# A new home for a staged weight part, and another order of block loads, between a mixer and its experts

**Profiler page.** One profiled execution on the slowest core, in us unless ns is written; L12 is line 12 of the kernel. 1 busy time (PEld: TensorE's weight loads), 2 busy tenths in 40 slices (PEclk: granted clock), 3 DMA queues, 4 the chain that ended last, 5 costly groups with the idle time before them and its releaser, 6 DMA issues.

```text
span 1176.0 us, 20192 instructions
## 1 busy us (share of the span) xinstructions
PE 1028.1 (87%) x8177; PEld 808.9 (69%) x8177; DVE 505.4 (43%) x979; ACT 381.2 (32%) x571; POOL 427.2 (36%) x192
## 2 busy tenths in 40 slices
PE   8999999999999999999999989976766766767686
PEld 6999999999999999797989788342322322323232
DVE  4347966601146886766854633121111111111113
ACT  5554354444457656334243434110000000000002
POOL 6767778888876775142031371000000000000000
PEclk9999999999999999999999999998888888888888
DMA  7644546566655544115220977999999999999995
GB/s 249 218 136 146 172 135 181 179 185 191 181 177 179 180 144 142 38 37 215 85 77 22 362 303 294 356 426 428 428 428 428 428 428 428 428 428 428 428 423 224
DMA packets 43570, 304.75 MB, mean 259 GB/s; under 512 B 5093, under 2 KB 5477, under 8 KB 30441
## 3 DMA queue, kind: packets, MB, share of 16 engines
q1 hardware_dynamic: 43208, 303.21, 68.3%
q10 hardware_dynamic: 288, 0.52, 0.1%
HBM read 302.67 MB, written 1.05 MB: 258 GB/s over the span
## 4 chain that ended last, share of the span: by engine, by line
PE 57%; DMA 26%; DVE 9%; issue 2%; POOL 2%; SPq 2%; ACT 2%; DVEq 0%; ACTq 0%; POOLq 0%
DMA arena<-gate_up 24%; PE bank L481 11%; PE bank L483 11%; PE bank L482 11%; PE bank L1351 7%; PE bank L859 5%; PE bank L1372 3%; DMA weights<-front 1%; PE bank L823 1%; DVE arena L2078 1%; POOL rounded L2903 1%; DMA arena<-down 1%; SPq L2988 1%; PE bank L1094 1%; PE bank L1073 1%
## 5 line engine op out<-in xcount | busy, mean ns | idle before, releaser
L2903 POOL TENSOR_TENSOR rounded<-weights,rounded 128x1024 fp32r<-128x1024 f32 x152 | 370.1, 2462 | 159.8 <-ACT rounded L1437 150.5
L481 PE MATMUL bank<-rounded 128*128 128x256 f32 (+2 forms) x776 | 219.4, 283 | 2.8 <-POOL rounded L2903 2.0
L482 PE MATMUL bank<-rounded 128*128 128x256 f32 (+2 forms) x776 | 216.5, 279 | 0.0
L483 PE MATMUL bank<-rounded 128*128 128x256 f32 (+2 forms) x776 | 216.4, 279 | 0.0
L1437 ACT ACTIVATE rounded<-weights 128x1024 fp32r<-128x1024 f32 x146 | 147.2, 1052 | 83.1 <-PE bank L483 52.0
L481 PE MATMUL bank<-rounded,rounded 128*128 128x256 f32 (+3 forms) x552 | 159.9, 290 | 2.3 <-DVEq L2333 0.7
L483 PE MATMUL bank<-rounded,rounded 128*128 128x256 f32 (+3 forms) x552 | 157.5, 285 | 0.0
L482 PE MATMUL bank<-rounded,rounded 128*128 128x256 f32 (+3 forms) x552 | 157.4, 285 | 0.0
L481 PEld LDWEIGHTS bank<-rounded 128*128 128x128 f32 (+1 forms) x776 | 145.4, 187 | 5.2 <-POOL rounded L2903 2.7
L483 PEld LDWEIGHTS bank<-rounded 128*128 128x128 f32 (+1 forms) x776 | 145.5, 188 | 0.0
L482 PEld LDWEIGHTS bank<-rounded 128*128 128x128 f32 (+1 forms) x776 | 145.2, 187 | 0.3 <-issue 0.2
(11 more groups left out here) (462 smaller groups left out, 1458.4 us busy)
## 6 DMA issues: line engine op xcount, KB each, us to landing
weights<-front SPq DMA_DIRECT2D x165, 512.0 KB, 4.3
arena<-down SPq DMA_DIRECT2D x31, 2048.0 KB, 21.8
weights<-gate_up SPq DMA_DIRECT2D x28, 2048.0 KB, 34.1
arena<-gate_up SPq DMA_DIRECT2D x28, 2048.0 KB, 33.6
weights<-front SPq DMA_DIRECT2D x4, 2048.0 KB, 8.0
arena<-gate_up SPq DMA_DIRECT2D x4, 1536.0 KB, 34.3
weights<-gate_up SPq DMA_DIRECT2D x4, 1024.0 KB, 14.2
weights<-gate_up SPq DMA_DIRECT2D x4, 768.0 KB, 8.2
```

The costliest lines, as they stand in the source:

```text
L481: nc.tensor.matmul(out, a[0], b[1], start=start, stop=False)
L482: nc.tensor.matmul(out, a[0], b[0], start=False, stop=False)
L483: return nc.tensor.matmul(out, a[1], b[0], start=False, stop=stop)
L2903: nc.gpsimd.tensor_tensor(lo, raw[q % RAW], hi.bitcast(f32), ALU.subtract).then_inc(sem("w_lo"), 1)
```

**Starting point.**

| | before |
|---|---|
| median of three runs | 1172.59 us (1170.87 to 1176.24) |
| profiled execution | 1179.27 us, span 1176.0 us |
| TensorE matmuls busy | 1028.1 us, 87% |
| VectorE, ScalarE, GpSimd busy | 43%, 32%, 36% |
| bytes moved | 304.75 MB, mean 259 GB/s |
| chain that ended last | TensorE 57%, DMA 26%, VectorE 9% |
| mean granted clock | 0.942 |

**Task.**

```python
def hybrid_mixer(h, ...):                   # its end
    o = rms_norm_2(o, out_norm_g) * jax.nn.silu(zf)
    y_d = o.reshape(bsz, seq_len, V_WIDTH).astype(h.dtype) @ w_delta
    merged = jax.nn.sigmoid(gate_f) * y_f + jax.nn.sigmoid(gate_d) * y_d
    return merged @ w_out

def hierarchical_moe(h, ...):               # router and experts
    hn = rms_norm_2(h, norm_g).reshape(-1, d)
    gl = (hn @ w_rg) + b_rg                 # group logits, top 1 of 8
    el = (hn @ w_re) + b_re                 # expert logits, top 2 of 8 in that group
    ...
    def expert_block(args):
        x_blk, e = args
        return (jax.nn.silu(x_blk @ w_gate[e]) * (x_blk @ w_up[e])) @ w_down[e]
```

**Modification.** The set that parts 2, 7 and 12 use moves from v_tok's place to k_tok's. Part 2 is queued behind the wait for block GD+1. Parts 8 and 9 go ahead of odd block 2, part 10 ahead of odd block 3. Odd block 1 is queued right behind even block 1; odd block 0 waits for the sums of squares ahead of the router, since the squares (h_pairs) now lie in its home. The first refill of the even blocks goes in four steps (of 1, 2, 2 and 3 of 8 chunks) in place of three (1, 3, 4).

```diff
--- before.py
+++ after.py
@@ -237,6 +237,7 @@
         qT = qT_and_v[:, 0:HEADS * SEQ].rearrange("p (h t) -> p h t", h=HEADS)
         v_T = [qT_and_v[:, i * 4 * LEN:(i + 1) * 4 * LEN].rearrange("p (h t) -> p h t", h=4) for i in range(2)]
         kT = place(HEADS * LEN).rearrange("p (h t) -> p h t", h=HEADS)
+        k_tok_at = top[0]
         k_tok = place(TT * D).rearrange("p (t c) -> p t c", t=TT)
         y_four, y_sum_lo_r = chunked(both(KD * SEQ), KD)
         v_tok_at = top[0]
@@ -381,8 +382,9 @@
         last_rows = [w_router.rearrange("p k c -> p (k c)")[:, 0:512], place(512)]
 
         y_sum_hi_r = h1_lo_r
-        part_at = [RING + v_tok_at if i == 4 else 2 * i * QUARTER for i in range(5)]
-        set_raw = [arena[:, v_tok_at:v_tok_at + QUARTER] if i == 4 else weights[:, 2 * i * QUARTER:(2 * i + 1) * QUARTER]
+        home_at = k_tok_at
+        part_at = [RING + home_at if i == 4 else 2 * i * QUARTER for i in range(5)]
+        set_raw = [arena[:, home_at:home_at + QUARTER] if i == 4 else weights[:, 2 * i * QUARTER:(2 * i + 1) * QUARTER]
                     for i in range(5)]
         set_lo = [rounded(at, QUARTER) for at in part_at]
         set_hi = [rounded(at + QUARTER, QUARTER) for at in part_at]
@@ -395,8 +397,9 @@
 
             return sem(PART_IN[part_set(n)]), PART_BEFORE[part_set(n)] + 16 * (n // 5 + 1)
 
-        assert r_values_end + KD * SEQ <= top[0] - 1
-        h_sq = arena[:, r_values_end:r_values_end + KD * SEQ].rearrange("p (k t) -> p k t", k=KD)
+        h_pairs = [arena[:, at:at + 2 * SEQ].rearrange("p (k t) -> p k t", k=2)
+                   for at in (v_tok_at, v_tok_at + 2 * SEQ, v_tok_at + 4 * SEQ, r_values_end)]
+        assert r_values_end + 2 * SEQ <= home_at and v_tok_at + 6 * SEQ <= ARENA - 6 * BLOCK
         xg = m_T.rearrange("p k t -> p (k t)")[:, 0:D].rearrange("p (k s) -> p k s", k=KD)
         yb = m_T.rearrange("p k t -> p (k t)")[:, D:2 * D]
 
@@ -1251,7 +1254,7 @@
                 pe.wait_ge(sem("squares"), 13 + j + 1)
                 for t, f in enumerate(sums_of):
                     for k in (2 * j, 2 * j + 1):
-                        last = nc.tensor.matmul(f.bank[:, 0:1], h_sq[:, k, t * P:(t + 1) * P], ones[:, 0:1],
+                        last = nc.tensor.matmul(f.bank[:, 0:1], h_pairs[k // 2][:, k % 2, t * P:(t + 1) * P], ones[:, 0:1],
                                                 start=k == 0, stop=k == KD - 1)
                     if j == 3:
                         end(f, last)
@@ -1343,14 +1346,14 @@
                 if u == 1:
                     pe.wait_ge(sem("odd_in"), 32 * m + 32)
                 if u == 0:
-                    pe.wait_ge(sem("late_even"), 64 * m + 128)
+                    pe.wait_ge(sem("late_even"), 96 * m + 192)
                 for k in ks:
                     if u == 1 and k == ODD_CUT:
                         pe.wait_ge(sem("late_odd"), 32 * m + 32)
                     for j in range(PER):
                         last = nc.tensor.matmul(banks[3][j * CAP:(j + 1) * CAP, :], xg[:, k, j * CAP:(j + 1) * CAP],
                                                 gate_up[u][j][:, k * 2 * FE:(k + 1) * 2 * FE], start=k == 0, stop=k == KD - 1)
-                    if u == 0 and k in (0, KD // 2 - 1):
+                    if u == 0 and k in (0, 2, 4):
                         last.then_inc(sem("part_used"), 1)
                     if k == KD - 1:
                         last.then_inc(sem("gate_up"), 1)
@@ -1849,7 +1852,7 @@
 
             for j in range(4):
                 act.wait_ge(sem("h2"), 2 * j + 1)
-                nc.scalar.activation(h_sq[:, 2 * j:2 * j + 2, :], res[:, 2 * j:2 * j + 2, META:], ACT.Square).then_inc(sem("squares"), 1)
+                nc.scalar.activation(h_pairs[j], res[:, 2 * j:2 * j + 2, META:], ACT.Square).then_inc(sem("squares"), 1)
                 if j == 0:
                     round_part(14)
                     round_part(15)
@@ -2986,7 +2989,7 @@
                 for j in js:
                     name = "odd_in" if u else f"slot{WHOLE_SLOT[4 + j]}_in"
                     sp.dma_start(gate_up[u][j], of_group("gate_up", q, j)).then_inc(sem(name), 16)
-                    sp.sem_inc(sem("late_odd" if u else "late_even"), 16 if u else 32)
+                    sp.sem_inc(sem("late_odd" if u else "late_even"), 16 if u else 48)
 
             def load_even_part(q, a, b):
 
@@ -3047,37 +3050,40 @@
             load_part(0)
             load_part(1)
             sp.wait_ge(sem("o_b"), 4)
-            load_part(2)
             sp.dma_start(w_router, A["w_router"]).then_inc(sem("router_in"), 16)
             load_gate_up(0, 0, [0])
             load_down_first(0, 0)
             last = readers[f"block{GD + 1}"]
             sp.wait_ge(full[last.b], last.n + 1)
+            load_part(2)
             load_part(3)
             load_part(4)
             load_down_second(0)
-            for n in (5, 6, 7): load_part(n)
+            for n in range(5, 10): load_part(n)
             load_gate_up(1, 1, [2])
-            for n in (8, 9): load_part(n)
+            load_part(10)
             load_gate_up(1, 1, [3])
-            for n in range(10, N_PARTS): load_part(n)
+            for n in range(11, N_PARTS): load_part(n)
             sp.wait_ge(sem("merged2"), 4)
             load_gate_up(0, 0, [1])
+            load_gate_up(1, 1, [1])
             part_done(14)
             load_gate_up(0, 0, [3])
             part_done(15)
             load_gate_up(0, 0, [2])
-            load_gate_up(1, 1, [0, 1])
-            last = fills["router1"]
-            sp.wait_ge(full[last.b], last.n + 1)
+            for name in ("router1", "ssq41"):
+                sp.wait_ge(full[fills[name].b], fills[name].n + 1)
+            load_gate_up(1, 1, [0])
             for half in range(2):
                 sp.dma_start(last_rows[half], A["last_rows"][:, half * 512:(half + 1) * 512]).then_inc(sem("router_in"), 16)
             sp.wait_ge(sem("part_used"), 1)
             load_even_part(2, 0, 1)
             sp.wait_ge(sem("part_used"), 2)
-            load_even_part(2, 1, KD // 2)
+            load_even_part(2, 1, 3)
+            sp.wait_ge(sem("part_used"), 3)
+            load_even_part(2, 3, 5)
             sp.wait_ge(sem("gate_up"), 3)
-            load_even_part(2, KD // 2, KD)
+            load_even_part(2, 5, KD)
             sp.wait_ge(sem("down"), 8)
             load_down_second(1)
             load_down_first(2, 0)
```

**Estimate beforehand.** The matmul engine's chain was taken to rule up to about 736 us, transfers at 427 GB/s from 764 us on. Plus 9.9 us for the late spread, minus 3.9 given back, net 6.0: 1178.6 us, range 1169 to 1183.

**Outcome.** Change in run time: +1.1%.

The changed kernel takes 1185.56 us (median of four runs, 1184.98 to 1187.62); beside it the kernel before took 1173.14 us (1170.87 to 1176.24). The ratio is 1.0106, with a 95% interval of 1.0084 to 1.0129: slower by some 12.4 us.

The account below looks back on a forecast made before the run.

Parts of the forecast that it names:

- the main cause: Before TensorE's row spread: part 2's later load holds up its rounding, the root and the spread, plus 9.9 us.
- The step that was off: Part 2's load, issued at about 657.5 us: the old lag of 4.4 us from issue to rounding holds, giving 661.9.
- What parts 8 and 9 give back: Matmuls at 684 to 692 us: parts 8 and 9 leave the odd block's shadow; of 4.5 us, 3.9 come back.
- The step that failed: Parts queue around the odd blocks: 3.9 us given back, with no cost stated for parts now behind both blocks.
- Odd block 1 earlier and the four-step refill: Transfers at 736 to 744 us: idle share filled, but next transfers wait for products near 760; counted 0.
- The end moves with the time at which the experts start: Tail from 764 us: fixed bytes at 427 GB/s, so the end follows the first refills' start, set by the matmul chain.
- The rival named in the prediction: Root of the output norm: not held up, so the 3.9 us given back remain, about 1168.7 us; no separate chance.

**Why the prediction was right in direction and wrong in size.**

The forecast was 1178.6 us, 6.0 us more than before, with a range up to 1183. The kernel took 1185.56 us, 12.4 us more and outside the range. The direction and the main cause were right; the sum was half of the truth, because one term was too small and another was missing.

**The main cause, foreseen and mis-sized.** Part 2's new home is where the squared output rows lie, so its load waits until they have been used, and ScalarE has its rounding ahead of the root of the output norm. TensorE's row spread needs that root. The prediction put the delay of the spread at 9.9 us (its own steps add up to 10.0: the issue moves from 647.47 to 657.5, and all behind it was carried over). The spread came 11.5 us late (a wait of 11.77 us where 0.28 was), and the stretch around it took 22.5 us where it had taken 10.7, 11.8 more. The step that was off is the transfer's time: the 4.4 us of the old load were carried over, but the old one was first in an empty queue. The new one was issued 9 us after two 2 MB blocks, the second of which landed 3.7 us after that issue, and its own rounding began 6.1 us after it. From there on all went as foreseen: the root 2.4 us behind the start of the rounding, the spread 3.3 us behind the root's.

This cause is shown from both sides. With the load moved late in the old kernel and nothing else, the time was 1183.39 us beside 1174.2 us, ratio 1.0089. With the changed kernel's rounding of part 2 put behind the root, the last gate and the roundings of the rows that w_delta multiplies, it was 1174.03 us beside 1172.58 us, ratio 1.0004, with part 2 loaded as late as ever. So it is the order on ScalarE that turns a late load into lost time. The root is just the first item that pays: with the root alone ahead, TensorE waited 8.3 us for the next one, and the time was 1180.74 us.

The Trainium skill, page "TensorE: Matmul & The Clock Gate", section "Architectural detail: the array is 16× 32×32, not 1× 128×128", calls ScalarE's queue a strict FIFO. The traces agree: ScalarE idles 14.81 us in front of the rounding with the root behind it, and with the root put ahead of the rounding the spread waits 0.28 us and not 11.77.

**What parts 8 and 9 give back, right.** The prediction had 3.9 us for the stall that they lose by no longer standing behind a 2 MB block; the stretch from the first products with w_delta to the first with w_out fell from 28.0 to 24.0 us, and to 24.2 with the new order of parts and odd blocks alone.

**The step that failed: nothing was said of who stands behind the odd blocks now.** Odd blocks are the 2 MB expert blocks that share the queue with the 512 KB parts. The prediction credited the old stall and put the cost to the parts that now follow both odd blocks at nothing, without a reason. Part 11 follows them, lands 11.44 us after its issue, and costs TensorE a wait of 2.86 us, with the clock at 0.77 and 0.62 in the windows around and behind it; the stretch from the first products with w_out to the experts grew by 4.5 us. With the new order of parts and odd blocks alone the kernel took 1174.28 us beside 1174.2: the gain and the new stall cancel. Pushing parts 10 and 11 ahead as well moved the stall to part 12 (13.59 us to land, 1187.64 us in all). With part 2's rounding out of the way and parts up to 12 ahead it moved to part 13 (10.46 us, 1177.03 us). The Trainium skill, page "DMA: Bandwidth & Descriptors", section "Queues, rings and completion order", has each DMA engine consume the descriptors of a ring in their order. The trace agrees with what follows from it: loads of 512 KB land in 4.3 us by the median over the program, in 8.90 us behind one odd block (part 8 before the change) and in 10 to 14 us behind two.

**Odd block 1 earlier and the four-step refill, counted as 0, not contradicted.** From the first expert product to the reload of the down block it took 24.0 us before and 22.3 after, but that difference lies in the clock of one group of products: 22.3 us also stand in two kernels with the old three-step refill (the one with part 2's load late alone, the one with the new order alone), and 23.9 in one with four steps (part 2's rounding moved behind). No run timed either of the two alone. The kernel with both in it and the main cause undone stands level with the one before.

**The end moves with the time at which the experts start, right.** From the reload of the down block to the end it took 416.2 us before and 415.8 after, at 427 GB/s in both.

The rival named in the prediction, a late part 2 swallowed by slack, with 1168.7 us, didn't come about: the stretch behind the late load grew by 11.8 us, and the experts started later. Even with the root no longer held up the kernel stayed above that time, at 1180.74 us with the root alone ahead and at 1174.03 us with all first items ahead, for the stall at part 11 remains. Summed up: 11.8 - 4.1 + 4.5 = 12.2 us, where the prediction had 9.9 - 3.9 = 6.0. Both misses went the same way, so none hid the other.

**What to carry to other kernels.**

Before a buffer is moved, ask not only when its new home is free, but what stands behind the first use of the buffer in that engine's program; here a load issued some 10 us later cost nothing that the times could tell with its rounding placed behind all that the first products need, and 10.4 us in the old kernel with the root of a norm, which doesn't use the part, behind it. When small urgent loads and large patient ones share a queue, a large one moved back has a new neighbour: name the part that now stands behind it and its deadline before counting the stall that goes. How late it lands is not the whole price: before the change part 10, behind the second odd block, was rounded only 10.3 us after its issue, and TensorE didn't wait for it, while part 11 in the changed kernel took 11.4 us and made it wait 2.86.

**What the runs showed of the hardware that I had not expected.**

- VectorE's 128x72 scalings of the router weights take 247 ns each by the median, but some take 2.4 us, as long as one GpSimd operation: one in the kernel before, two (2431 and 2447 ns) in the kernel with part 2's rounding moved behind. They end as a GpSimd operation ends (within 0.1 us), and the short ones run where GpSimd pauses. The changed kernel's timeline has eight in 3.71 us, from 675.65, beside GpSimd's pair from 673.55; beside GpSimd's three in a row the eight took 5.93 us. The scalings of the kernel before, then those of the kernel with the rounding moved behind (count, shortest/median/longest ns):

```profile
L2697 DVE TENSOR_SCALAR arena<-arena x8: 244/246/2442, 667.5 to 670.9; 128x72 f32<-128x72 f32 x8
```

```profile
L2700 DVE TENSOR_SCALAR arena<-arena x8: 245/247/2447, 662.7 to 668.4; 128x72 f32<-128x72 f32 x8
```

  The Trainium skill, page "SBUF — State Buffer", section "Who interferes with whom", describes a port pair that VectorE and GpSimd share under an exclusive lock; scalings as long as a GpSimd operation (2.4 us) agree with that.
- The first 64 expert products took 8.77 us in the profile before and 7.07 us after, behind the same idle time of 2.1 us: the granted clock was 0.57 in the first 4 us of the one and 1.00 in the other. It was 7.07 us in the profiles of four more of the kernels and 8.7 to 8.8 in two; the old and the new refill stand in either group (with the kernel before at 8.77). Such a difference of 1.7 us between two profiles is not the change's; what decides it stays open.
- After the wait of 11.77 us the granted clock was 0.50 up to 672 us, and the spread took 2.08 us where it had taken 1.20. Little of this shows in the length of the stretch: 11.5 of its 11.8 us more are the delay of the spread. Behind the short wait for part 11 it weighs more: the wait was 2.86 us, the windows stood at 0.77 and 0.62, and the stretch grew by 4.5 us; that the clock is the rest is argued and not shown.
